# Cross attentions' output projections by seven block products per head

## The diff under test

The cross attentions' projections use `output_products` with a new kind, `CROSS`: one unit per head, so four units and 28 products. GpSimd makes the row sums of units 0 and 1 and the head sums of all units; VectorE makes the row sums of units 2 and 3. The last head's values are multiplied inside the projection, after the third product's first use. The weights are loaded by rows instead of by quarters of columns. The normalisation takes its input from the seven banks (`add_products_and_normalise`). The transposes of tile 0 now stand at the beginning of `moe`, behind two (layer 0) or one (layer 1) of the filler products. The loads into the place of the heads' results (`MIXED_PLACE`) wait for the normalisation's last read instead of for the projection's slots.

```diff
+            if kind == CROSS:                                   # row_sums
+                fourths = at(0, 4, 512)
+                pairs = [at(PROJ + 2048 + 1024 * n, 2, 512) for n in (0, 1, 2, 0)]
+                return [[pair[:, 0, :], pair[:, 1, :], fourths[:, u, :]] for u, pair in enumerate(pairs)]
...
                     elif s == MIXED_PLACE:
-                        sp.wait_ge(slots_used, before - 2 - int(values_ahead(layer)))
+                        sp.wait_ge(y_taken, NT * (2 * FIRST_LAYERS + 2 * (layer + 1)))
...
-                load_linear(A["xa_wo_2"][layer])
+                load_rows_out(A["xa_wo_2"][layer], CROSS)
...
-            def output_linear(srcT, stored):
...
-                def await_sums():
-                    pe.wait_ge(rows_made, t_rows_made.next())
+                def await_sums(u):
+                    if kind == CROSS and u >= 2:
+                        pe.wait_ge(late_rows_made, t_late_rows.next())
+                    else:
+                        pe.wait_ge(rows_made, t_rows_made.next())
                     pe.wait_ge(heads_made, t_heads_made.next())
...
                     if u == 0:
                         ins = part(u, 2)
...
-                        await_sums()
+                        await_sums(u)
                         part(u, 3)
                         behind_first()
                         part(u, 1)
                         part(u, 6)
                         if bank_read is not None:
                             pe.wait_ge(*bank_read)
-                        part(u, 5)
+                        last = part(u, 5)
+                        if kind == CROSS:
+                            last.then_inc(output_sums_used, 1)
...
+                if seventh_free is not None:
+                    pe.wait_ge(*seventh_free)
                 for u in range(4):
                     part(u, 7).then_inc(slots_used, 1)
                 for u in range(4):
                     last = part(u, 4)
...
                     for n in range(2):
-                        cross_values(h + n, layer)
-                output_linear(mixT, {b: (pv_done, first + b + 1) for b in range(KD)})
+                        if h + n < XA_HEADS - 1:
+                            cross_values(h + n, layer)
+                output_products(CROSS, [[(pv_done, first + 2 * max(u, 1) + 2)] for u in range(XA_HEADS)], lambda: cross_values(XA_HEADS - 1, layer),
+                                (logit_full, XA_HEADS * (layer + 1)), bank_read=(pv_done, first + 2 * XA_HEADS),
+                                seventh_free=(pv_done, first + 2 * XA_HEADS - 2))
...
             def moe(layer):
-                await_transposes()
...
+                pe.wait_ge(y_taken, t_taken.n - 1)
+                values(2 if values_ahead(layer) else 1)
+                x_columns(0)
+                await_transposes()
...
-                values(6 if values_ahead(layer) else 2)
+                values(4 if values_ahead(layer) else 1)
...
             def projection_sums(kind):                          # GpSimd
                 slots, stored, xT_free = projection_slots.pop(0)
-                for u, (s, loaded) in enumerate(slots):
+                for u, (s, loaded) in enumerate(slots[:2] if kind == CROSS else slots):
                     pool.wait_ge(slot_full[s], loaded)
-                    if u == (2 if kind else 0):
+                    if u == (0 if kind in (0, CROSS) else 2):
                         pool.wait_ge(*xT_free)
                     make_rows(ring[:, s, :].rearrange("p (k n) -> p k n", k=2), row_sums(kind)[u])
                 for u in range(4):
                     for produced in stored[u]:
                         pool.wait_ge(*produced)
                     make_heads(head_quarters(kind, u), head_sums(kind)[u])
...
+            def sum_output_rows(layer):                         # VectorE
+                for u in (2, 3):
+                    s = (place[0] + u) % RING
+                    dve.wait_ge(slot_full[s], ring_fill[s] + 16)
+                    if u == 3:
+                        dve.wait_ge(output_sums_used, layer + 1)
+                    matrix = ring[:, s, :].rearrange("p (k n) -> p k n", k=2)
+                    sum_weights([matrix], *[[v.unsqueeze(1)] for v in row_sums(CROSS)[u]]).then_inc(late_rows_made, 1)
...
                 cross_attention()
+                sum_output_rows(layer)
                 passed(4)
-                add_and_normalise(ALPHA_2)
+                add_products_and_normalise(ALPHA_2, cross_first, cross_third, cross_common, cross_second)
                 moe(layer)
```

More of the change, by code:

```diff
@@ L313, in build @@
         PROJECTION_UNITS = (((6, 7), (0, 1), (2, 3), (4, 5)), ((0, 1), (2, 6), (7, 3), (4, 5)), ((6, 7), (0, 1), (2, 3), (4, 5)),
-                            ((0, 1), (2, 3), (4, 5), (6, 7)))
-        LATENT = 3
+                            ((0, 1), (2, 3), (4, 5), (6, 7)), ((0, 1), (2, 3), (4, 5), (6, 7)))
+        LATENT, CROSS = 3, 4
         early_row_sums = spare_flat[:, 0:3072].rearrange("p (u i n) -> p u i n", u=2, i=3)
@@ L331, in head_sums @@
         def head_sums(kind):
+            if kind == CROSS:
+                used_values = at(PROJ, NT, 4, 2, P)
+                return [[used_values[:, t, u, n, :] for t, n in ((0, 0), (0, 1), (1, 0))] for u in range(4)]
             if kind == LATENT:
@@ L336, in head_sums @@
                 late = [at(QKT + 17 * SEQ + 384 * n, 3, P) for n in range(2)]
-            return [first_head_sums[:, u, :, :] for u in range(2)] + late
+            return [[sums[:, i, :] for i in range(3)] for sums in [first_head_sums[:, u, :, :] for u in range(2)] + late]
         def head_quarters(kind, u):
@@ L401, in build @@
         sg_square = at(3072, 512)
+        cross_second, cross_third, cross_first, cross_common = [at(PROJ + 2048 + 512 * n, 512) for n in (0, 1, 2, 4)]
         mla_first, mla_third = [at(PROJ + 3072 + 512 * n, 512) for n in range(2)]
@@ L484, in build @@
         rows_made, heads_made = sem("rows_made"), sem("heads_made")
+        late_rows_made, output_sums_used = sem("late_rows_made"), sem("output_sums_used")
         chunk_first, chunk_copied = sem("chunk_first"), sem("chunk_copied")
@@ L895, in _ @@
             t_taken = Tally(y_taken)
-            t_rows_made, t_heads_made = Tally(rows_made), Tally(heads_made)
+            t_rows_made, t_heads_made, t_late_rows = Tally(rows_made), Tally(heads_made), Tally(late_rows_made)
             t_selected, t_out = Tally(selected), Tally(pair_out)
@@ L916, in mm, with output_products @@
                 return nc.tensor.matmul(o, lhsT, rhs, start=start, stop=stop, skip_group_check=not one_group)
-            def output_linear(srcT, stored):
[L920 to L941, removed]
+            def output_products(kind, stored, behind_first, xT_free, loads=(1, 1, 1, 1), free_slots=0, bank_read=None, seventh_free=None):
                 rows = []
@@ L951, in part @@
                     first, second, fourth = sums[u]
-                    stationary = {1: h11, 2: h12, 3: heads[u][:, 2, :], 4: h22, 5: heads[u][:, 0, :], 6: heads[u][:, 1, :], 7: h21}[n]
+                    stationary = {1: h11, 2: h12, 3: heads[u][2], 4: h22, 5: heads[u][0], 6: heads[u][1], 7: h21}[n]
                     moving = {1: w11[:, 0, :], 2: w21[:, 0, :], 3: w22[:, 0, :], 4: fourth, 5: first, 6: second, 7: third[:, 0, :]}[n]
                     return mm(out_banks[n], stationary, moving, start=u == 0, stop=u == 3)
-                def await_sums():
-                    pe.wait_ge(rows_made, t_rows_made.next())
+                def await_sums(u):
[3 more added lines that the diff above has]
+                        pe.wait_ge(rows_made, t_rows_made.next())
                     pe.wait_ge(heads_made, t_heads_made.next())
@@ L2588, in memory_attention @@
                         cross_outputs(h + n)
+                first_product(cross_first)
             def moe(layer):
@@ L2817, in make_heads @@
                 h11, h12, h21, h22 = quarter
-                first, second, fourth = [sums[:, i, :] for i in range(3)]
+                first, second, fourth = sums
                 settle(nc.gpsimd.tensor_tensor(first, h21, h22, ALU.add))
@@ L2851, in _ @@
             find_roots(NT // 2, 8)
-            find_roots(NT * 4 // 2, 2)
+            find_roots(NT // 2, 2)
+            projection_sums(CROSS)
+            find_roots(NT * 3 // 2, 2)
             projection_sums(LATENT)
-            find_roots(NT * 3 // 2, 2)
+            find_roots(NT // 2, 2)
+            projection_sums(CROSS)
+            find_roots(NT * 2 // 2, 2)
         @block.vector
```

## What the kernel has to compute

```python
def mem_cross_attention(x, mem, wq, wkv, wo):
    q = (x @ wq).reshape(B, S, XA_HEADS, XA_HEAD)          # 4 heads of 256
    kv = (mem @ wkv).reshape(B, M, 2, XA_HEADS, XA_HEAD)
    k, v = kv[:, :, 0], kv[:, :, 1]
    s = jnp.einsum('bqhd,bmhd->bhqm', q, k) * (XA_HEAD ** -0.5)
    pr = jax.nn.softmax(s, axis=-1)
    o = jnp.einsum('bhqm,bmhd->bqhd', pr, v)
    return o.reshape(B, S, D) @ wo                          # 256x1024 @ 1024x1024

for layer in range(2):
    ...
    xa = mem_cross_attention(h, mem, xa_wq[layer], xa_wkv[layer], xa_wo[layer])
    h = layer_norm_2(DN_ALPHA * h + xa, ln2_g[layer], ln2_b[layer])
    ff = hier_moe(h, ...)          # 32 experts, 201 MB of weights per layer
    h = layer_norm_2(DN_ALPHA * h + ff, ln3_g[layer], ln3_b[layer])
```

## The kernel as it stood

| | |
|---|---|
| median of 3 runs | 2835.69 us (2834.72 to 2838.29) |
| profiled execution, its own time | 2830.84 us |
| its span | 2829.1 us |
| TensorE matmul busy | 2520.5 us, 89% |
| VectorE, ScalarE, GpSimd busy | 43%, 13%, 7% |
| DMA, mean over the span | 249 GB/s, 703.57 MB |
| DMA from 2400 to 2600 us | 421 GB/s, share 1.01; TensorE busy 140.7 of 200 us |
| TensorE from 2340 to 2360 us | 19.75 of 20 us; DMA 288 GB/s |

### Profiler output for the unedited kernel

One profiled execution on the slowest core, in us unless ns is written; L12 is line 12 of the kernel. 1 busy time (PEld: TensorE's weight loads), 2 busy tenths in 40 slices (PEclk: granted clock), 3 DMA queues, 4 the chain that ended last, 5 costly groups with the idle time before them and its releaser, 6 DMA issues.

```text
span 2829.1 us, 37953 instructions
## 1 busy us (share of the span) xinstructions
PE 2520.5 (89%) x16098; PEld 1634.7 (58%) x16098; DVE 1226.6 (43%) x2543; ACT 381.3 (13%) x865; POOL 210.5 (7%) x224
## 2 busy tenths in 40 slices
PE   9999999999999999999999999866658999766665
PEld 5779755796568957699457785322223675322221
DVE  4766645676456757786646642000002453000002
ACT  1410002100031001310022111000000412000000
POOL 0300013000120000400003000000000310000000
PEclk9999999999999999999999999988888999987888
DMA  8354544544526436265341868999999547999998
GB/s 322 120 163 158 187 135 129 184 160 163 181 96 194 157 126 206 89 194 179 121 150 30 313 246 323 422 420 422 421 421 383 202 185 301 421 421 421 421 421 341
DMA packets 245773, 703.57 MB, mean 249 GB/s; under 512 B 18795, under 2 KB 123753, under 8 KB 197219
## 3 DMA queue, kind: packets, MB, share of 16 engines
q1 hardware_dynamic: 244304, 699.30, 65.4%
q10 hardware_dynamic: 1299, 1.83, 0.2%
HBM read 698.20 MB, written 1.05 MB: 247 GB/s over the span
## 4 chain that ended last, share of the span: by engine, by line
PE 73%; DMA 21%; SPq 2%; ACT 2%; DVE 2%; issue 1%; DVEq 0%; ACTq 0%
PE lin L916 45%; PE sco L916 16%; PE trp L916 9%; DMA ring<-in_moe_w_down 6%; DMA ring<-in_moe_w_gate 3%; DMA ring<-in_moe_w_up 3%; DMA arena<-in_moe_w_gate 3%; DMA arena<-in_moe_w_down 3%; DMA arena<-in_moe_w_up 2%; SPq L748 2%; PE trp L1085 1%; PE trp L1181 1%; ACT arena L2327 0%; ACT arena L2303 0%; DMA x<-in_moe_w_down 0%
## 5 line engine op out<-in xcount | busy, mean ns | idle before, releaser
L916 PE MATMUL lin<-ring,arena 128*128 128x512 f32 (+4 forms) x1852 | 679.7, 517 | 2.6 <-ACT arena L2303 1.3
L916 PE MATMUL sco<-arena 128*32 128x512 f32 (+6 forms) x2528 | 548.3, 514 | 112.8 <-DMA ring<-in_moe_w_up 26.1
L916 PEld LDWEIGHTS lin<-ring,arena 128*128 128x128 f32 (+1 forms) x1852 | 344.2, 190 | 292.0 <-issue 268.5
L916 PE MATMUL sco<-ring,arena 128*32 128x512 f32 (+2 forms) x1620 | 393.8, 711 | 131.8 <-DMA arena<-in_moe_w_up 39.6
L916 PEld LDWEIGHTS sco<-arena 128*32 128x32 f32 (+3 forms) x2528 | 195.9, 149 | 284.1 <-issue 274.0
L916 PE MATMUL lin<-arena 128*128 128x128 f32 (+8 forms) x2824 | 339.5, 297 | 3.5 <-ACT arena L2303 1.3
L3714 DVE TENSOR_TENSOR arena<-arena,sco 128x512 f32<-128x512 f32 x16 | 11.0, 687 | 759.4 <-PE sco L916 759.4
L916 PEld LDWEIGHTS lin<-arena 128*128 128x128 f32 (+3 forms) x2824 | 262.2, 169 | 61.1 <-issue 42.2
L916 PEld LDWEIGHTS sco<-ring,arena 128*32 128x32 f32 (+1 forms) x1620 | 102.5, 134 | 277.0 <-issue 268.9
L916 PE MATMUL trp<-arena 128*128 128x128 f32 (+2 forms) x1584 | 217.6, 292 | 0.9 <-ACT arena L2490 0.7
L916 PE MATMUL lin<-arena,ring 128*128 128x128 f32 (+1 forms) x1720 | 207.3, 284 | 0.7 <-DVE arena L3643 0.7
(11 more groups left out here) (364 smaller groups left out, 2335.5 us busy)
## 6 DMA issues: line engine op xcount, KB each, us to landing
ring<-in_w_gate_up SPq DMA_DIRECT2D x88, 1024.0 KB, 5.9
ring<-in_moe_w_up SPq DMA_DIRECT2D x66, 1024.0 KB, 26.7
ring<-in_moe_w_down SPq DMA_DIRECT2D x65, 1024.0 KB, 27.0
ring<-in_moe_w_gate SPq DMA_DIRECT2D x61, 1024.0 KB, 26.7
arena<-in_moe_w_gate SPq DMA_DIRECT2D x54, 1024.0 KB, 26.8
arena<-in_moe_w_up SPq DMA_DIRECT2D x51, 1024.0 KB, 26.4
arena<-in_moe_w_down SPq DMA_DIRECT2D x47, 1024.0 KB, 26.7
ring<-in_w_down SPq DMA_DIRECT2D x44, 1024.0 KB, 5.4
```

Of the source, the lines that this page charges most:

```text
L916: return nc.tensor.matmul(o, lhsT, rhs, start=start, stop=stop, skip_group_check=not one_group)
```

## Measured

Run time went up by 0.6%.

| | before | after |
|---|---|---|
| median of 5 runs | 2835.69 us (2833.88 to 2838.69) | 2851.68 us (2848.36 to 2855.69) |
| ratio | 1 | 1.006, 95% interval 1.0049 to 1.007 |
| span of the profiled execution | 2829.1 us | 2853.9 us |
| TensorE matmul busy | 2520.5 us | 2526.9 us |
| VectorE, GpSimd busy | 1226.6, 210.5 us | 1260.8, 247.9 us |

The change costs 16.0 us, by the medians.

What follows compares the result with a forecast made beforehand. TensorE was taken to bound the kernel until the experts' weights, streamed at 421 GB/s, take over; saved products, wait and longer normalisation left the router 3.3 us later per layer, 6.6 us in two, giving 2842 us, range 2835 to 2848.

Steps and rivals of the forecast that it cites:

- Four products fewer save 3.4 us: Cross attentions' projection: 28 instead of 32 products, each about 0.86 us, save 3.4 us per layer.
- TensorE idles 5.7 us behind the first product, for GpSimd's sums: Projection: first product ends at about 2343.6 us, GpSimd's sums come at about 2349.3, so TensorE idles 5.7 us before product 3.
- The projection ends 1.3 us later than before: End of layer 1's projection: the wait outweighs the saved products, so products and values end at about 2374.3 us, 1.3 later.
- The router is ready 3.3 us later: Router, behind projection and normalisation: starts some 3.3 us later per layer.
- VectorE's part alone: Normalisation behind the projection: tile 1 is done 6.7 us after the projection's end, where before it took 4.7 us.
- Weight slots come free later, so two layers lose 6.6 us in all: Experts' weight loads: slots come free first at about 2368 instead of 2362 us; the two layers' delays total 6.6 us.
- The way to a faster kernel that the prediction named: Projection: with GpSimd's sums ready in time, router 2.4 us earlier per layer, 2831 us; faster by over 0.2% had chance 0.09.

## Looking back

### Why the prediction was right in its direction and wrong in its size

The prediction was 2842 us, 2835 to 2848, for a loss by a wait for GpSimd. The kernel took 2851.68 us, a loss of 16.0 us and outside the range. The wait was forecast rightly; what failed is that it was priced as idle time alone, and that the work moved behind the projection's end had no term.

The main cause of the loss is the order of GpSimd's sums. The third product needs the head sums of unit 0, and GpSimd makes the rows of two units first; TensorE idles for 5.3 us per layer and then works at half clock. With GpSimd making unit 0's head sums right behind that unit's rows (and unit 1's behind its own), and nothing else changed, the kernel took 2837.58 us against 2833.77 for the kernel before: a loss of 3.8 us instead of 16.0, a ratio of 1.0012 instead of 1.006.

Point by point, per layer:

- *Four products fewer save 3.4 us.* Right: the last 26 products take 22.3 us, 0.86 us each, and the projection has 28 instead of 32.
- *TensorE idles 5.7 us behind the first product, for GpSimd's sums.* Right, 5.3 us. Both ends of the wait were later than forecast: the first product by 1.4 us, because VectorE's softmax scaling takes 2.07 and 2.51 us beside GpSimd's sums instead of 0.62, and the sums by 1.2 us, mostly because GpSimd takes 1.6 to 1.7 us per row operation beside VectorE's. The wait's length came out close partly by luck, as the two errors nearly cancel in it. The slower scaling was not in the sum; it adds 1.4 us before the first product. With GpSimd's sums cut to a few columns the scalings were back at 0.62 us.
- *The projection ends 1.3 us later than before.* This is the step that failed first: it ends 4.7 us later. The wait was priced as idle time alone. Behind it the granted clock is 0.58, and product 3 with the last head's values takes 4.85 us instead of 2.6. With six products of constants placed in the wait, which stayed as long, the clock was 1.00 and they took 2.66 us.
- *The router is ready 3.3 us later.* It is 9.3 us later. Apart from the 4.7 us above, the stretch behind the projection grew from 8.8 to 13.4 us, where 2.0 us more were forecast. Of these 4.6 us, 2.6 are one filler product and tile 0's transposes with their copy. The transposes stood inside the projection before; the prediction left them out of the projection's new end and gave them no term behind it, though tile 0 is now normalised only when the products are over. Most of the other 2.0 us is a second fall of the clock, to 0.70: the four filler products between the router's two tiles take 5.1 us instead of 3.5. VectorE's part alone, which the prediction priced, is ready 7.8 us behind the projection's end instead of the 6.7 us forecast.
- *Weight slots come free later, so two layers lose 6.6 us in all.* The four slots that the projection's weights hold come free, and take experts' weights, some 10 us later relative to the scores, not six. In the kernel before, with only the loads into these four slots held back until the projection's end, the time rose from 2834.8 to 2841.39 us with the router unmoved. In the changed kernel the loss of 16.0 us is no more than the 18.5 us by which the two routers are late, so this delay seems hidden behind the router's; no run has it alone in the changed kernel.

Added up from the trace, the projection's end moves by about 1.4 (softmax) + 5.5 (wait, to the third product's start) + 2.3 (clock) - 3.4 (products) - 0.9 (transposes moved out) = 4.9 us, against a measured 4.7. With the 4.6 us behind it that is 9.3 us per layer, or 18.5 in two, where 3.3 and 6.6 were forecast. The experts' stream passes this on nearly whole: 16.0 us were measured.

The way to a faster kernel that the prediction named, sums ready in time, goes the way it said at about half the size: it forecast the router 2.4 us earlier per layer and 4.8 us in all, and with GpSimd's sums cut to a few columns the router came 1.6 us earlier and the kernel took 2832.54 us against 2834.8, ratio 0.9992 (0.9983 to 1.0002), which is not clear of no change. Even then the work behind the projection's end, tile 0's transposes included, is 2.9 us longer than before.

What stays open: why the clock falls a second time at the router, at some 1.7 us per layer, and whether the wait has a part in it. In the one traced execution of each kernel it fell at the router in both layers of the changed kernel; with constants in the wait it did so in layer 0, and in layer 1 right behind the router (0.50 from 2401 to 2407 us). With the head sums made earlier, and in the kernel before, it did not fall there. But it also fell where TensorE had no wait in the projection at all: to 0.50 from 2390 to 2393 us, some 5 us behind layer 1's router, with GpSimd's sums cut, and to 0.50 from 1728 to 1731 us, as layer 0's router ends, with only the four loads held back in the kernel before. So this part of the loss is not shown to come from the order of the sums.

### What to carry to other kernels

When products are traded for sums on another engine, look for the first product that needs a sum, add up that engine's whole queue up to it, in the order in which it is issued, and put what is needed first at the head. Price a wait of TensorE of some microseconds as the idle time plus what runs behind it at half clock, read from a row at that level. GpSimd and VectorE side by side are not to be costed from rows where each ran alone, and work that moves from the middle of a matrix product to its end can cost more there: tile 0's transposes took 0.9 us inside the projection and, with their copy and one filler product, 2.6 us behind it.

### What was not expected of the hardware

- After 5.3 us without a product, TensorE's granted clock was 0.58 over the next 5.5 us; with products of constants in the same gap it was 1.00. Useless work on TensorE, off the result's path, shortened the work behind it from 4.85 to 2.66 us.
- VectorE's scaling of 128x256 float32 elements went from 0.31 us to 1.04 and 1.25 us on the mean beside GpSimd's sums, although it reads one tensor; GpSimd's operations of 128x512 elements stayed at about 1.27 us beside these scalings, but took 1.6 to 1.7 us beside VectorE's row sums, which themselves took 1.6 to 1.75 us instead of 0.69.
- In the kernel before, four loads of 1 MB per layer, held back so that the first went out at 1718.61 instead of 1705.04 us (the scores were 2.4 us later in that execution), cost 6.6 us over two layers with the router on time: the experts' stream runs at 421 GB/s, a share of 1.01, so bytes not fetched ahead are paid later. With all loads held back for some 71 us the price was 28 us per layer.
